# A gated MLP's down-projection with tokens stationary and 512 weight columns streamed, and a last norm by rows

## Chip, cores and metric

The kernel runs on all 8 cores of one Trainium2 chip. Each core works out 256 of the 2,048 tokens (one block of 128 from the front of the sequence, one from its end) and nothing is exchanged between cores. The metric is the device time in microseconds of the slowest core.

## The reference

One layer of a decoder trunk and a final norm, all in float32, with 1,024 features:

```python
h = rmsnorm(x, norm1_g)
proj = h @ w_in                       # a gating part, q/k/v, a pooling part
y = concat([y_a, y_b, y_c])           # chunked gate, stick-breaking attention, pool mixer
y = rmsnorm(y as 16 heads of 64, mix_norm_g)
x = x + y @ w_o
h = rmsnorm(x, norm2_g)
# conv_gated_ffn: z = h @ w_up (2 x 2816 columns), causal convolution of width 3, then
x = x + (silu(g) * u) @ w_down        # w_down is 2816 x 1024
return rmsnorm(x, final_g)            # x * rsqrt(mean(x * x) + 1e-6) * final_g
```

## The kernel before

Features lie on the partitions and tokens on the columns, in chunks of 128 features. A core's own tokens are two blocks of 128, each with two halo tokens ahead of it for the convolution: 260 columns (`TOK`), of which 256 are its own (`OWN`). Every float32 product is made of three float32r products: each operand is split into a high part (ScalarE rounds it, `high_...`) and a low part (VectorE or GpSimd subtracts, `low_...`), and `split_products` issues high x high, high x low and low x high on TensorE (lines 214 to 216).

The order on each engine is written out by hand, with semaphores between the engines. Within one engine instructions run in program order. After the attention come these stages:

- Head norms. Squares of the mixed outputs (`square_y`, line 1165), sums by head (`sum_heads`, line 2026, with a column of ones per head), means on VectorE (`head_means`, lines 1559 and 1560), the power -1/2 on GpSimd (`inverse_heads`, lines 892 and 893), a copy that spreads each value over 64 columns (`spread_heads`, lines 1568 and 1569), and transposes that bring it to the feature layout (`turn_heads`, line 2047). It is done in four groups of two chunks, and the two token blocks and the two halos are separate instructions: four to each step of `BLOCK_ROWS`.
- Output projection (`output`), residual (`add_residual`, line 1681), and the splits of its result. The raw loads of w_o and of w_up are issued by SyncE.
- Up-projection: 44 steps `up(i)` of 24 matmuls, 128x128 weights against 260 columns, into six banks in turn. A step needs its weights split: ScalarE rounds them (`high_up`, line 1238), and the low part is made by VectorE for the numbers in `DVE_UP` (line 1674) and by GpSimd for the others (line 967). The norm of its input is applied behind it: while `up(0)` to `up(2)` run, the sums of squares are taken (line 2140), inverted on GpSimd (line 978), spread by VectorE (line 1707) and transposed into the bank `y_acc` (line 2172); ScalarE copies that to `rstd2` (line 1253), with which VectorE scales every bank (`scale_z`, line 1713). Then follow the three taps of the convolution, SiLU, the gate, and the split of the gated chunk (`high_g`, `low_g`). `up(i)` from 6 on waits until the bank of `up(i - 6)` is free.
- Down-projection: for each of 8 chunks of output features 22 chunks of the hidden width, w_down's 128x128 blocks stationary and the 256 gated tokens moving. w_down comes in 16 pieces of 128x1408 into four half slots (`load_down`, line 751) and is split by `high_d` (line 1281) and `low_d` (line 1741), with room for two output chunks.
- End: for each output chunk VectorE adds the residual (line 1762), ScalarE squares (line 1303) and scales by the gain (line 1305), GpSimd sums the squares over chunks (line 963). After the last chunk come the sum over partitions, the mean (line 1768), the power (line 985), a spread copy (line 1770), two transposes (line 2194), four multiplies of 128x512 (line 1775) and four stores (line 768).

```python
for dc in range(KD):                  # down-projection, TensorE, 8 output chunks
    for f in range(NF):               # 22 chunks of the hidden width
        mm = split_products(pe, down_bank(dc)[:, 0:OWN],
                            [(hi[:, f], lo[:, f], m["g_hi"][:, f], m["g_lo"][:, f])], ...)
```

## Time and profile before

| | |
|---|---|
| median of three runs | 590.1 us (589.86 to 629.05) |
| the profiled execution | 572.58 us |
| its span, slowest core | 570.9 us (cores: 568.0 to 570.9) |
| mean granted clock of TensorE, core 4 | 0.985 of full |
| busy: TensorE, VectorE, ScalarE, GpSimd | 96%, 69%, 55%, 52% |
| bytes moved by the DMA queues | 80.2 MB, 140 GB/s |

Busy times are of one profiled execution on its slowest core. Matmuls are pipelined: one lasts 0.28 us and more in the profile, while the next one starts much earlier, so the distance of starts says what one costs. "PEclk" is the clock that was granted to TensorE, as a share of full speed. The DMA queue of SyncE (SP) carries all loads and stores. An idle time shown in brackets is that of the engine ahead of the instruction, with what ended it.

### The profile page before, as it was taken

Reading aid. Unit: us, or ns where it says so; the run is one execution under the profiler, and the core shown is the slowest. Engines: PE = TensorE matmul, PEld = TensorE weight load, DVE = VectorE, ACT = ScalarE, POOL = GpSimd, SP = SyncE. Lnnn points to the kernel's source line nnn. Section 1 sums busy time; section 2 is a strip of 40 time slices with the busy share of each in tenths; the row PEclk is TensorE's granted clock in tenths of the full one; section 3 lists DMA queues with packets and bytes.
Section 4 is the critical chain, followed back from the end, with each engine's and each line's share of the span. In section 5 each row is a group of like instructions: output and inputs, shape, how many; then the busy total and the mean of one; then the engine's idle time right before and its main releaser. Section 6 shows DMA issues by size and latency. Waiting matters only on the chain.

```text
span 570.9 us, 11151 instructions; the slowest of 8 cores (568.0 to 570.9 us)
## 1 busy us (share of the span) xinstructions
PE 550.4 (96%) x4140; PEld 522.4 (92%) x4140; DVE 394.4 (69%) x678; ACT 315.6 (55%) x594; POOL 296.7 (52%) x319
## 2 busy tenths in 40 slices
PE   7999999999999999999999999989999999999994
PEld 6898899999999899998998879989999999999993
DVE  2979968695766798677678976766667766655432
ACT  5776575353544565564456745537665666534420
POOL 4633678351415366483544585639988888301110
PEclk9999999999999999999999979989999999999997
DMA  8986945353443516132134134745774756045502
GB/s 226 329 269 171 226 131 126 97 113 106 101 121 79 144 53 133 56 78 55 34 79 149 38 103 138 241 148 194 248 235 160 272 170 208 1 141 170 199 1 73
DMA packets 34740, 80.18 MB, mean 140 GB/s; under 512 B 6528, under 2 KB 15104, under 8 KB 34560
## 3 DMA queue, kind: packets, MB, share of 16 engines
q1 hardware_dynamic: 34688, 79.49, 48.4%
q8 instruction: 33, 0.54, 0.4%
q14 instruction: 19, 0.16, 0.1%
HBM read 68.45 MB, written 1.05 MB: 122 GB/s over the span
## 4 chain that ended last, share of the span: by engine, by line
PE 73%; DVE 9%; issue 7%; POOL 4%; ACT 3%; DMA 2%; SPq 1%; POOLq 0%; DVEq 0%; ACTq 0%
PE proj L214 11%; PE proj L216 11%; PE proj L215 11%; PE turned L214 6%; PE turned L216 6%; PE turned L215 6%; PE z L214 4%; PE z L216 3%; PE z L215 3%; PE z L1863 3%; PE turned L1884 3%; POOL gate L844 2%; DMA w_raw<-in_w_first 2%; PE y_acc L1903 1%; DVE x_lo L1686 1%
## 5 line engine op out<-in xcount | busy, mean ns | idle before, releaser
L967 POOL TENSOR_TENSOR up_lo<-up_raw,up_hi 128x1024 fp32r<-128x1024 f32 x28 | 68.1, 2442 | 21.8 <-ACT up_hi L1238 21.6
L214 PE MATMUL proj<-x_hi,wk_hi 128*128 128x256 f32 x256 | 74.4, 291 | 0.8 <-DVE wk_lo L1323 0.8
L215 PE MATMUL proj<-x_lo,wk_hi 128*128 128x256 f32 x256 | 72.3, 283 | 0.0
L216 PE MATMUL proj<-x_hi,wk_lo 128*128 128x256 f32 x256 | 72.3, 283 | 0.0
L838 POOL COPY carry<-keep 128x2 f32<-128x2 f32 (+1 forms) x56 | 10.4, 187 | 95.8 <-DVE keep L1399 52.7
L214 PE MATMUL proj<-wv_hi,x_hi 128*128 128x512 f32 x128 | 52.3, 409 | 0.0
L216 PE MATMUL proj<-wv_hi,x_lo 128*128 128x512 f32 x128 | 50.2, 392 | 0.0
L214 PEld LDWEIGHTS proj<-x_hi,wk_hi 128*128 128x128 f32 x256 | 48.8, 191 | 1.4 <-DVE wk_lo L1323 1.1
L215 PE MATMUL proj<-wv_lo,x_hi 128*128 128x512 f32 x128 | 49.9, 390 | 0.0
L215 PE MATMUL turned<-g_lo,wd_hi 128*128 128x256 f32 x176 | 49.5, 282 | 0.0
L216 PE MATMUL turned<-g_hi,wd_lo 128*128 128x256 f32 x176 | 49.5, 281 | 0.0
L214 PE MATMUL turned<-g_hi,wd_hi 128*128 128x256 f32 x176 | 49.5, 281 | 0.0
L794 POOL TENSOR_TENSOR x_lo<-x_raw,x_hi 128x512 fp32r<-128x512 f32 x30 | 39.6, 1325 | 17.9 <-ACT x_hi L1019 17.9
L215 PEld LDWEIGHTS proj<-x_lo,wk_hi 128*128 128x128 f32 x256 | 48.9, 191 | 0.0
L216 PEld LDWEIGHTS proj<-x_hi,wk_lo 128*128 128x128 f32 x256 | 48.8, 191 | 0.0
L1418 DVE TENSOR_TENSOR att<-turned,att 128x512 fp32r<-128x512 f32 x48 | 32.3, 674 | 14.4 <-ACT att L1091 14.4
L844 POOL TENSOR_TENSOR gate<-keep,gate 128x512 f32<-128x512 f32 (+1 forms) x36 | 41.0, 1140 | 0.0
L1080 ACT ACTIVATE gate<-z 128x512 f32<-128x512 f32 (+1 forms) x36 | 20.6, 571 | 36.3 <-PE z L1863 34.0
L1741 DVE TENSOR_TENSOR wd_lo<-wd_raw,wd_hi 128x1408 fp32r<-128x1408 f32 x16 | 28.3, 1805 | 12.9 <-ACT wd_hi L1281 12.9
L214 PE MATMUL z<-x_hi,up_hi 128*128 128x260 f32 x128 | 36.5, 285 | 0.0
L215 PE MATMUL z<-x_lo,up_hi 128*128 128x260 f32 x128 | 36.1, 282 | 0.0
L216 PE MATMUL z<-x_hi,up_lo 128*128 128x260 f32 x128 | 36.0, 282 | 0.0
(322 smaller groups left out, 1911.4 us busy)
## 6 DMA issues: line engine op xcount, KB each, us to landing
up_raw<-in_w_up SPq DMA_DIRECT2D x30, 512.0 KB, 5.7
wd_raw<-in_w_down SPq DMA_DIRECT2D x16, 704.0 KB, 5.8
x_raw<-in_x_tiles SPq DMA_DIRECT2D x28, 256.0 KB, 3.7
x_tok<-in_x_tokens SPq DMA_DIRECT2D x14, 512.0 KB, 4.4
up_raw_more<-in_w_up SPq DMA_DIRECT2D x14, 512.0 KB, 4.3
w_raw<-in_w_first SPq DMA_DIRECT2D x11, 512.0 KB, 9.1
k_t<-k_hi SPq DMA_DIRECT2D x32, 128.0 KB, 2.4
k_t<-k_lo SPq DMA_DIRECT2D x32, 128.0 KB, 2.4
```

Of the source, the lines that this page charges most:

```text
L214: pe.matmul(out, sh, mh, start=first and i == 0, stop=False)
L215: pe.matmul(out, sh, ml, start=False, stop=False)
L216: mm = pe.matmul(out, sl, mh, start=False, stop=last and i == n - 1)
L794: pool.tensor_tensor(x_low(X)[:, ks, 0:w], x_raw(X, q), x_high(X)[:, ks, 0:w].bitcast(F32), ALU.subtract).then_inc(xlo_done, 1)
L838: pool.tensor_copy(carry_of(n), m["keep"][0:r, n % RING, 0:w, 0]).then_inc(carried, 1)
L844: pool.tensor_tensor(g, m["keep"][0:r, n % RING, 0:w, 1:TW + 1], g, ALU.mult).then_inc(weighted, 1)
L967: pool.tensor_tensor(m["up_lo"][:, i % 4], up_raw(i).rearrange("p (k f) -> p k f", k=KD), m["up_hi"][:, i % 4].bitcast(F32), ALU.subtract) ...
L1080: act.activation(m["gate"][0:r, n % RING, 0:w], zz, ACT.Sigmoid).then_inc(gate_done, 1)
L1418: dve.tensor_tensor(att_columns(r, 1, own), turned[r % 2][:].rearrange("p (c t) -> p c t", t=P), att_columns(r, 0, own).bitcast(F32), ALU. ...
L1741: dve.tensor_tensor(m[f"wd_lo{dc % 2}"][:, fs], m["wd_raw"][:, dc % 2].rearrange("p (f d) -> p f d", f=NF)[:, fs], m[f"wd_hi{dc % 2}"][:, ...
L1863: mm = pe.matmul(out, m["q_t"][:, h, a, own], k_t[T % 2][:, h], start=a == 0, stop=a == 1)
L1884: mm = pe.transpose(bank[:, (2 * c + x) * P:(2 * c + x + 1) * P], gate[:, x, keys], ident[:])
```

## The change

- Down-projection: the gated tokens are stationary, 128 at a time, and 512 columns of w_down move. The output has tokens on the partitions; its 1,024 columns are made as two halves of 512, each with two banks (one for each token block). w_down comes as 22 pairs of 128x1024, loaded into three raw slots and split into ten slots (`WD_SLOTS`). Of the last four pairs first all products of block 0 are made, then those of block 1.
- Residual: `turn_residual` transposes x2 into the banks ahead of the products, eight transposes for the first half (behind `up(4)`), eight for the second (between the halves).
- Last norm: ScalarE squares each bank with a sum over its row, and the power is one value for each token. The gain comes as a row that is broadcast over the partitions.
- Head norms: the halo tokens of both blocks are one block of four rows, and the power is one instruction for each group.
- Up-projection: `up(3)` is moved ahead of the transposes of the inverse norm, `high_up(6)` ahead of ScalarE's copy of them, and the low part 5 goes from GpSimd to VectorE, ahead of the spread copy.

The core of the diff:

```diff
-DVE_UP = (0, 2, 4)
+DVE_UP = (0, 2, 4, 5)
...
+DW = 512
+NPAIR = NF // 2
+NPAIRS = 2 * NPAIR
+WD_SLOTS = 10
+WD_RAWS = 3
+LAST_PAIRS = 4
...
+HEAD_ROWS = [P] * NBLK + [NHALO]
...
-        def down_bank(dc):
-
-            return turned[dc % 2]
+        def down_bank(half, b):
+
+            return turned[b] if half else (y_acc, misc)[b]
+
+        def wd_home(p, part):
+
+            s, name = p % WD_SLOTS, "hi" if part == 0 else "lo"
+            if s < 4:
+                return m[f"wd_{name}_a"][:, s]
+            return m[f"wd_{name}_b"][:, s - 4] if s < 6 else m[f"wd_{name}_c"][:, s - 6]
...
+                    sp.wait_ge(w_split, W_END)
+                    sp.dma_start(m["g_bc"][:], io["g_final"].to_broadcast([P, D])).then_inc(gf_loaded, 16)
...
-            def load_down(dc, part):
-                if dc >= 2:
-                    sp.wait_ge(wd_split, 2 * (dc - 2) + part + 1)
-                cs = slice(part * NF // 2 * P, (part + 1) * NF // 2 * P)
-                sp.dma_start(m["wd_raw"][:, dc % 2, cs], io["w_down"][dc][:, cs]).then_inc(wd_loaded[2 * (dc % 2) + part], 16)
+            def load_down(p):
+                if p >= WD_RAWS:
+                    sp.wait_ge(wd_split, p - WD_RAWS + 1)
+                sp.dma_start(m["wd_raw"][:, p % WD_RAWS], io["w_down"][p // NPAIR, p % NPAIR]).then_inc(wd_loaded[p % WD_RAWS], 16)
...
+            for p in range(4, NPAIRS):
+                load_down(p)
+            sp.wait_ge(out_left, 1)
+            sp.wait_ge(out_right, 1)
+            sp.dma_start(io["out"][0], m["y_out"][:, 0]).then_inc(out_stored, 16)
+            sp.wait_ge(out_left, 2)
+            sp.dma_start(io["out"][1][:, 0:DW], m["y_out"][:, 1, 0:DW]).then_inc(out_stored, 16)
+            sp.wait_ge(out_right, 2)
+            sp.dma_start(io["out"][1][:, DW:D], m["y_out"][:, 1, DW:D]).then_inc(out_stored, 16)
+            sp.wait_ge(out_stored, 48)
...
-                pool.wait_ge(head_mean, 3 * g + 3)
-                for b in range(BPT):
-                    pool.tensor_tensor(m["y_stat"][:, 1, b, cols], m["y_stat"][:, 0, b, cols], m["minus_half"][:, 0:w], ALU.pow).then_inc(head_pow, 1)
-                pool.tensor_tensor(m["y_stat_halo"][:, 1, :, cols], m["y_stat_halo"][:, 0, :, cols], m["minus_half"][0:HALO, 0:NBLK * w].rearrange("p (b c) -> p b c", b=NBLK), ALU.pow).then_inc(head_pow, 1)
+                pool.wait_ge(head_mean, 2 * g + 2)
+                if g == 0:
+                    pool.wait_ge(stat_ready, 1)
+                pool.tensor_tensor(m["y_stat"][:, 1, :, cols], m["y_stat"][:, 0, :, cols], m["minus_half"][:, 0:3 * w].rearrange("p (b c) -> p b c", b=NBLK + 1), ALU.pow).then_inc(head_pow, 1)
...
-            for dc in range(KD - 1):
-                sum_squares(dc, x3_squared, x3_summed, slice(0, OWN))
-            pool.wait_ge(mean3_done, 1)
-            pool.tensor_tensor(m["x3_stat"][:, 1, 0:2], m["x3_stat"][:, 0, 0:2], m["minus_half"][:, 0:2], ALU.pow).then_inc(pow3_done, 1)
+            for b in range(NBLK):
+                pool.wait_ge(mean3_done, b + 1)
+                pool.tensor_tensor(m["x3_stat"][:, 4, b:b + 1], m["x3_stat"][:, 3, b:b + 1], m["minus_half"][:, 0:1], ALU.pow).then_inc(pow3_done, 1)
...
-            for i in range(2, 6):
+            for i in range(2, 7):
...
+            def high_d(p):
+                act.wait_ge(wd_loaded[p % WD_RAWS], 16 * (p // WD_RAWS + 1))
+                if p == 4:
 
                     act.wait_ge(wu_split_dve, len(DVE_UP))
                     act.wait_ge(wu_split_pool, len(POOL_UP))
-                if dc >= 2:
-                    act.wait_ge(down_done, dc - 1)
-                fs = slice(part * NF // 2, (part + 1) * NF // 2)
-                act.activation(m[f"wd_hi{dc % 2}"][:, fs], m["wd_raw"][:, dc % 2].rearrange("p (f d) -> p f d", f=NF)[:, fs], ACT.Copy).then_inc(wd_high, 1)
+                if p == 6:
+                    act.wait_ge(up_done, 2 * NF)
+                if p == 2 * WD_SLOTS:
+                    act.wait_ge(down_done, NBLK)
+                elif p >= WD_SLOTS:
+                    act.wait_ge(pair_used, p - WD_SLOTS + (0 if p > 2 * WD_SLOTS else 1))
+                act.activation(wd_home(p, 0), m["wd_raw"][:, p % WD_RAWS], ACT.Copy).then_inc(wd_high, 1)
+
+            def square_out(half, b):
+
+                act.wait_ge(down_done, 2 * half + b + 1)
+                act.activation(m["x3_sq"][:, b], down_bank(half, b)[:], ACT.Square, scale=D ** -0.5,
+                               accum_out=m["x3_stat"][:, half, b:b + 1]).then_inc(x3_squared, 1)
+
+            def finish_left(b):
+
+                act.wait_ge(x3_gained, b + 1)
+                act.wait_ge(pow3_done, b + 1)
+                left = m["y_out"][:, b, 0:DW]
+                act.activation(left, left, ACT.Copy, scale=m["x3_stat"][:, 4, b:b + 1]).then_inc(out_left, 1)
...
+            for p in range(6, NPAIRS - 1):
+                high_d(p)
+            square_out(0, 0)
+            square_out(0, 1)
+            high_d(NPAIRS - 1)
+            square_out(1, 0)
+            finish_left(0)
+            square_out(1, 1)
+            finish_left(1)
...
+            low_up(5)
...
+            def low_d(p):
+                dve.wait_ge(wd_high, p + 1)
+                dve.tensor_tensor(wd_home(p, 1), m["wd_raw"][:, p % WD_RAWS], wd_home(p, 0).bitcast(F32), ALU.subtract).then_inc(wd_split, 1)
+
+            def gain_left(b):
+
+                dve.wait_ge(x3_squared, b + 1)
+                if b == 0:
+                    dve.wait_ge(gf_loaded, 16)
+                dve.tensor_scalar(m["x3_stat"][:, 2, b:b + 1], m["x3_stat"][:, 0, b:b + 1], 1.0, EPS, ALU.mult, ALU.add)
+                dve.tensor_tensor(m["y_out"][:, b, 0:DW], down_bank(0, b)[:], m["g_bc"][:, 0:DW], ALU.mult).then_inc(x3_gained, 1)
+
+            def finish_right(b):
+
+                dve.wait_ge(x3_squared, NBLK + b + 1)
+                dve.wait_ge(x3_gained, b + 1)
+                dve.tensor_tensor(m["x3_stat"][:, 3, b:b + 1], m["x3_stat"][:, 1, b:b + 1], m["x3_stat"][:, 2, b:b + 1], ALU.add).then_inc(mean3_done, 1)
+                dve.wait_ge(pow3_done, b + 1)
+                dve.scalar_tensor_tensor(out=m["y_out"][:, b, DW:D], in0=down_bank(1, b)[:], scalar=m["x3_stat"][:, 4, b:b + 1], in1=m["g_bc"][:, DW:D],
+                                         op0=ALU.mult, op1=ALU.mult).then_inc(out_right, 1)
...
+            for p in range(4, NPAIRS - 1):
+                low_d(p)
+            gain_left(0)
+            gain_left(1)
+            low_d(NPAIRS - 1)
+            finish_right(0)
+            finish_right(1)
...
+            def turn_residual(half, b):
+
+                for q in range(4):
+                    pe.matmul(down_bank(half, b)[:, q * P:(q + 1) * P], own_block(m["x2"][:, 4 * half + q], b), ident[:],
+                              is_transpose=True, start=q == 0, stop=False)
+
+            def down(p, blocks):
+
+                half = p // NPAIR
+                pe.wait_ge(wd_split, p + 1)
+                for e in range(2):
+                    f = 2 * (p % NPAIR) + e
+                    if half == 0:
+                        pe.wait_ge(g_split, f + 1)
+                    cols = slice(e * DW, (e + 1) * DW)
+                    for b in blocks:
+                        tokens = slice(b * P, (b + 1) * P)
+                        mm = split_products(pe, down_bank(half, b)[:], [(m["g_hi"][:, f, tokens], m["g_lo"][:, f, tokens], wd_home(p, 0)[:, cols], wd_home(p, 1)[:, cols])],
+                                            first=False, last=f == NF - 1)
+                        if f == NF - 1:
+                            mm.then_inc(down_done, 1)
+                return mm
...
             up(2)
+            up(3)
             pe.wait_ge(spread2_done, 2)
             for b, w in enumerate(BLOCK_ROWS):
                 mm = pe.transpose(own_block(y_acc[:, 0:TOK], b), m["x2_spread"][:, b] if b < NBLK else m["x2_spread_halo"][:, b - NBLK], ident[0:w, 0:w])
             mm.then_inc(bc2_done, 1)
-            for i in range(3, 2 * NF):
+            for i in range(4, 2 * NF):
                 up(i)
-            for dc in range(KD):
-                if dc >= 2:
-                    pe.wait_ge(x3_done, dc - 1)
-                else:
-
-                    pe.wait_ge(g_split, NF - 2)
-                    pe.wait_ge(conv_done, 2 * NF - 4)
-                hi, lo = m[f"wd_hi{dc % 2}"], m[f"wd_lo{dc % 2}"]
-                for f in range(NF):
-                    if f % (NF // 2) == 0:
-                        pe.wait_ge(wd_split, 2 * dc + 1 + f // (NF // 2))
-                    if dc == 0:
-                        pe.wait_ge(g_split, f + 1)
-                    mm = split_products(pe, down_bank(dc)[:, 0:OWN], [(hi[:, f], lo[:, f], m["g_hi"][:, f], m["g_lo"][:, f])], first=f == 0, last=f == NF - 1)
-                mm.then_inc(down_done, 1)
-            sum_last(x3_squared, x3_summed, 80, NBLK)
-            pe.wait_ge(spread3_done, 1)
-            for b in range(BPT):
-                mm = pe.transpose(y_acc[:, b * P:(b + 1) * P], m["x2_spread"][:, b], ident[:])
-            mm.then_inc(bc3_done, 1)
+                if i == 4:
+                    pe.wait_ge(x2_done, KD)
+                    pe.wait_ge(rstd2_done, 1)
+                    turn_residual(0, 0)
+                    pe.wait_ge(mean2_done, 3)
+                    turn_residual(0, 1)
+            for p in range(NPAIR - 1):
+                down(p, (0, 1)).then_inc(pair_used, 1)
+            down(NPAIR - 1, (0, 1))
+            pe.wait_ge(g_split, NF - 2)
+            pe.wait_ge(conv_done, 2 * NF - 4)
+            turn_residual(1, 0)
+            turn_residual(1, 1)
+            down(NPAIR, (0, 1)).then_inc(pair_used, 1)
+            for p in range(NPAIR + 1, NPAIRS - LAST_PAIRS):
+                down(p, (0, 1))
+            for b in range(NBLK):
+                for p in range(NPAIRS - LAST_PAIRS, NPAIRS):
+                    down(p, (b,))
...
-        "w_down": a["w_down"][0].reshape(NF, P, KD, P).transpose(2, 1, 0, 3).reshape(KD, P, NF * P),
+        "w_down": a["w_down"][0].reshape(NPAIR, 2, P, 2, DW).transpose(3, 0, 2, 1, 4).reshape(2, NPAIR, P, 2 * DW),
```

## Rows read from the trace of the kernel before

**Rows 1.** The page of core 4: its head, and busy time of each engine.

```profile
span 570.9 us, 11151 instructions; the slowest of 8 cores (568.0 to 570.9 us)
PE 550.4 (96%) x4140; PEld 522.4 (92%) x4140; DVE 394.4 (69%) x678; ACT 315.6 (55%) x594; POOL 296.7 (52%) x319
```

**Rows 2.** Stretches: busy us (and count) of PE, PEld, DVE, ACT, POOL, PEclk, DMA.

```profile
334.00:336.00 2.00, 2.00 (x6) 1.52 (x6) 1.93 (x4) 0.67 (x2) 2.00 (x3) 0.50 0.00 0
...
500.00:520.00 20.00, 20.00 (x171) 20.00 (x170) 11.56 (x11) 8.10 (x10) 1.14 (x2) 1.00 0.45 148
```

**Rows 3.** A down-projection matmul over its stage; the timeline of the V projection's stream.

```profile
L214 PE MATMUL turned<-g_hi,wd_hi x176: 277/282/283, 498.2 to 560.5; 128*128 128x256 f32 x176
...
155.31 0.40 PE L215 MATMUL proj<-wv_lo,x_hi 128*128 128x512 f32 x1
...
157.62 0.39 PE L216 MATMUL proj<-wv_hi,x_lo 128*128 128x512 f32 x1
```

**Rows 4.** Timeline of PE: head-norm transposes (start, duration).

```profile
344.37 0.38 PE L2047 MATMUL y_acc<-ident,head_spread 128*128 128x128 f32 x2
...
344.89 0.44 PE L2047 MATMUL proj<-ident,head_spread 128*128 128x128 f32 x2
```

**Rows 5.** Groups by form (busy us, mean ns, idle before), and landing of w_down's loads.

```profile
L1370 DVE SCALAR_TENSOR_TENSOR v_t<-proj,rcol,v_t 128x512 fp32r<-128x512 f32 x16 | 11.8, 736 | 13.3 <-ACT v_t L1059 13.3
...
L1081 ACT ACTIVATE z<-z 128x512 f32<-128x512 f32 x32 | 19.1, 597 | 0.0
...
L1594 DVE TENSOR_TENSOR wo_lo<-wo_raw,wo_hi 128x1024 fp32r<-128x1024 f32 x3 | 3.6, 1215 | 0.0
...
DMA to landing us min/median/max: 4.4/5.8/9.3
```

**Rows 6.** Timeline behind the last product, and the stores by line.

```profile
561.11 0.42 DVE L1762 TENSOR_TENSOR x<-turned,x 128x256 f32<-128x256 f32 x1 [7.49 <-PE turned L216]
...
562.67 0.16 DVE L1768 TENSOR_SCALAR x_stat<-misc 128x2 f32<-128x2 f32 x1 [1.15 <-PE misc L2140]
562.91 0.72 POOL L985 TENSOR_TENSOR x_stat<-x_stat,minus_half 128x2 f32<-128x2 f32 x1 [8.04 <-DVE x_stat L1768]
563.67 0.29 DVE L1770 COPY x_spread<-x_stat 128x256 f32<-128x256 f32 x1 [0.84 <-POOL x_stat L985]
...
L768 SPq DMA_DIRECT2D out<-y_out x4: 333/338/348, 565.5 to 567.3; - x4
```

**Rows 7.** Timeline of PE and POOL in the head norms.

```profile
329.04 1.38 PE L2026 MATMUL misc<-head_sel,y_sq 128*128 128x2 f32 x16
...
331.42 0.62 PE L2047 MATMUL z<-ident,head_spread 128*128 128x128 f32 x2 [0.33 <-DVE head_spread_halo L1569]
...
330.46 1.97 POOL L892 TENSOR_TENSOR y_stat<-y_stat,minus_half 128x4 f32<-128x4 f32 x2
332.41 1.63 POOL L893 TENSOR_TENSOR y_stat_halo<-y_stat_halo,minus_half 2x8 f32<-2x8 f32 x1
```

**Rows 8.** Timeline at the start of the up-projection; the last row is core 2.

```profile
374.97 2.44 DVE L1707 COPY x_spread<-x_stat 128x256 f32<-128x256 f32 x1 [1.49 <-POOL x_stat_halo L979]
...
377.66 0.44 PE L2172 MATMUL y_acc<-ident,x_spread 128*128 128x128 f32 x2 [1.81 <-DVE x_spread_halo L1708]
...
379.49 0.42 PE L214 MATMUL turned<-x_hi,up_hi 128*128 128x260 f32 x1
...
382.52 0.39 PE L216 MATMUL turned<-x_hi,up_lo 128*128 128x260 f32 x1
...
386.19 7.22 POOL L967 TENSOR_TENSOR up_lo<-up_raw,up_hi 128x1024 fp32r<-128x1024 f32 x3 [8.93 <-ACT up_hi L1238]
...
387.41 1.05 ACT L1238 ACTIVATE up_hi<-up_raw 128x1024 fp32r<-128x1024 f32 x1
...
388.65 0.39 PE L214 MATMUL z<-x_hi,up_hi 128*128 128x260 f32 x1
...
388.52 0.39 PE L214 MATMUL z<-x_hi,up_hi 128*128 128x260 f32 x1 [1.48 <-POOL up_lo L967]
```

139 lines of the change are left out of this document (54 added, 85 removed).

## The prediction

> **What bounds the kernel now.** I read the page first. All eight cores lie within 0.5% of each other, so core 4, the slowest, stands for the program, and its TensorE (PE) is busy for 96% of the span [rows 1]. As matmuls are pipelined, that alone proves little; the stretches show where it is true. From 500 us on PE never rests and has the full clock, with VectorE (DVE), ScalarE (ACT) and GpSimd (POOL) far below their limits [rows 2]. It rests around 377 us and behind 561 us. So there are four places to cost: the down-projection (498.2 to 561 us), the tail behind it, the head norms (318 to 350 us), and the start of the up-projection (373 to 395 us).
>
> **Down-projection.** Before, 8 output chunks x 22 chunks of the hidden width x 3 products = 528 matmuls of 256 columns. They start 118.7 ns apart, (560.5 - 498.2) / 525 [rows 3]: 62.7 us. After, 22 x 2 halves x 2 token blocks x 3 = 264 matmuls of 512 columns. The kernel has such a stream already, tokens stationary and 512 weight columns moving, in the V projection: ten starts cover 157.62 - 155.31 = 2.31 us, 231 ns each [rows 3]. 264 x 0.231 = 61.0 us: doubling the width saves 1.7 us, no more. I take this row, as it is the same form. The lower bound is pure streaming, 512 columns at 2.4 GHz, 213 ns: 56.3 us; the upper one twice the narrow step, 62.7.
> The Trainium skill (TensorE: Matmul & The Clock Gate, Back-to-back issue gap) states a start-to-start time of N / 2.4 ns plus 2.5 ns. By it the two streams would take 528 x 109.2 ns = 57.7 us and 264 x 215.8 ns = 57.0 us. The rows are 10 and 15 ns above the rule, and go before it.
> The residual is no longer added by DVE but turned into the banks by 16 transposes of 128x128. Two such and two of the halo hold PE from 344.37 to 344.89, 0.13 us each [rows 4]; eight cost 8 x 0.13 = 1.05 us. The second eight lie between the halves, on the path: +1.05. The first eight are costed below. The stage: -1.7 + 1.05 = -0.65 us.
> PE is fed in pairs of 128x1024 raw weights, each worth 12 x 0.231 = 2.77 us of products. ACT rounds one in 1.05 us [rows 8] and DVE takes the low part in 1.2 us [rows 5], 2.25 us in a row. With three raw slots and a landing of 5.8 us, the median of the 704 KB pieces [rows 5], a pair comes every (5.8 + 2.25) / 3 = 2.7 us. That is level with PE, but ten slots of split weights give a lead: pairs 0 to 3 are split under the up-projection, pair 4 some 4.8 us into the stage (DVE reaches it behind the last gated chunk), wanted at 11. From there three pairs cost a landing and 2.25 us: pair 7 at 4.8 + 8.05 = 12.9 us, wanted at 19.4; pair 16 at 37, wanted at 45.4. The slack of 6 to 8 us hides it: no cost. The new waits for used slots (pair 20 waits for the whole first half) open ten pairs, some 28 us, ahead; queued behind them on ACT are only the first half's squares and pair 21, due 20 us later.
>
> **Tail.** Before: the last product is out at 561.11 us, then residual add, square, sums on PE, mean, power, spread, two transposes, four multiplies and four stores to 570.9: 9.8 us [rows 6]. After, for the second token block (the first is finished under the second's 24 matmuls, 5.5 us): the square with its row sum on ACT, 0.60 us as for the same shape from PSUM [rows 5]; the sum's own cost is in no row, I take nothing, and a second pass of 0.6 us as the bound. Then add 0.16, power 0.72 [rows 6], and the product with scale and gain on DVE 0.74, as the V projection's form [rows 5]. Five hand-overs of 0.05 us (562.91 + 0.72 to 563.67 is one) make 0.25. The last store was issued at 567.3, 3.6 us from the end; up to 0.25 us go for the left half's store ahead of it in SP's queue. Sum 0.60 + 0.16 + 0.72 + 0.74 + 0.25 + 3.85 = 6.3 us: -3.5 us (bounds -2.9 and -3.8).
>
> **Head norms.** PE does not rest from 331.4 to 371, so what it no longer issues is gained. The halo rows of both blocks go in one transpose instead of two: 8 fewer, 1.05 us [rows 4]. The sums fall from 16 matmuls to 12 a time; 16 take 1.38 us, so 0.34 each time, 0.68 for the two on the path. The 0.33 us rest at 331.42 goes: POOL's powers, two of 1.0 and one of 1.63 us, become one of 12 elements a row; from 4 elements in 1.0 and 8 in 1.63 I extend to 2.3 instead of 3.6 us [rows 7]. ACT's second square costs some 0.25 us where PE does not wait for it. Together -2.0 us. Bounds: nothing, if another engine's chain holds the stage, and -4, if PE also keeps its clock (it was at half [rows 2]).
>
> **Start of the up-projection.** PE rested 1.81 us at 375.85 for the spread of the inverse norms, whose copy took 2.44 us beside a POOL subtraction, against 0.29 us for the same shape alone [rows 6, 8]. The change puts up(3) ahead of this wait, 24 x 0.12 = 2.88 us of cover, and gives DVE the low part of number 5 ahead of the copy. That takes 1.2 to 2.7 us from 373.5, the copy is done by 376.8, and PE asks at 378.73. POOL's next part starts only when ACT has rounded number 6, at 376.9. That rounding now lies ahead of the rstd copy on ACT, but is through 2.4 us before it is due. So the rest goes. Should POOL's part come before the copy, it ends at 379.3 and 0.6 us come back. The Trainium skill (SBUF — State Buffer, SBUF: two separate sides) states that the first holder of the port that DVE and POOL share keeps it for its whole instruction; the 2.44 us agree.
> What is late next? The transposes now follow up(3), at 378.73 instead of 377.66, so rstd and all that hangs on it (scale, taps, silu, ACT's rounding of number 7, POOL's low part 7) come 1.07 us later. Before, rounding 7 ended at 388.46 and low part 7 at 386.19 + 2 x 2.41 = 391.0, and up(7) began at 388.65 + 2.88 = 391.5 [rows 8]. After: rounding 389.5, low part 391.95, up(7) at 391.95, +0.4 us. PE would be there early: up(4) to 382.2, eight residual transposes to 383.25, up(5) and up(6) to 389.0. It rests 2.9 us, and the cover is spent in front of POOL; only the eight transposes ride free in it. Core 2, which kept its clock, shows this chain binding already: 1.48 us rest at 388.5, for POOL [rows 8].
> The clock: behind its 1.81 us rest core 4 ran 15 matmuls 0.216 us apart instead of 0.12, +1.5 us [rows 8]; core 2 did not. The new rest can bring it again, with no slack behind it: half of 1.5, +0.75 us (bounds 0 and 1.5). Together +1.15 us.
> At nothing go two more roundings and low parts under the up-projection (1.05 and 1.2 us once in six steps of 2.88), one low part fewer on POOL, and SP's store and gain issues: all lie beside PE's steps.
>
> **Sum.** -0.65 - 3.5 - 2.0 + 1.15 = -5.0 us, from 572.58 (span 570.9) to 567.6, -0.87%. The three runs' median is 590.1, 3.1% above that execution; I carry the ratio over: 590.1 x 0.9913 = 585.0 us.
>
> **Rivals.** (1) The supply of w_down binds. For: it is level with PE's need, and landings of 9.3 us occur [rows 5]. Against: the slack. It decides from a mean landing of 7.9 us on (13.8 + 4L > 45.4 for pair 16); at 9.3 us pair 19 is ready at 4.8 + 5 x 11.55 = 62.5 instead of 52.3 us: +10.2, 577.8, or 595.5 on the median's scale, slower. (2) The wide stream runs at its pure rate, 264 x 0.213 = 56.3 instead of 61.0 us: 562.9 or 580.1. Against: [rows 3]. The rule of the Trainium skill above would come near this case. (3) The chain behind rstd does not release up(7), so the cover is kept: up(7) at 389.0 and no drop of the clock, 3.65 us more: 563.9 or 581.2. Against: core 2. (4) The tail gives nothing, as the stores hold it: 571.1 or 588.6. Against: 6.2 of its 9.8 us are arithmetic.
>
> **How the numbers follow.** Forecast 0.56, supply 0.12, wide stream 0.10, cover kept 0.12, tail 0.04, others 0.06. The range: its low end is the forecast with (2), the full clock in the heads (-2) and no drop (-0.75), 560.1 or 577; its high end the supply case, 596. 2% is about what a measurement of this kernel can tell from no change. Faster than that (578.3) needs two or three gains together, 0.10; slower (601.9) needs more than the supply case, 0.07; within, 0.83.
>
> **What would show it.** Right: starts 231 ns apart and some 62 us from the first product to the last; no rest at 376 and one or two ahead of up(7), 2.9 us together; powers of 2.3 us; 6.3 us from the last product to the end. Wrong: PE resting for wd_lo (rival 1), starts under 220 ns (rival 2), no rest ahead of up(7) (rival 3).

## The result, and the profile after

| | before | after |
|---|---|---|
| median of 10 runs each, on one chip | 588.29 us | 575.19 us |
| lowest | 574.27 us | 566.93 us |
| ratio of after to before | | 0.9887, 95% interval 0.9845 to 0.9928 |

The change gains 1.1%: more than nothing by the interval, less than 2%. Both kernels have slower executions, in which some cores are granted a lower clock, and the ratio leaves these out; so it is not the ratio of the two medians (0.978), which depend on how many such executions each kernel happened to have. The forecast was a gain of 0.87%, 585.0 us with a range of 577 to 596. The ratio that was forecast (0.9913) lies inside the interval; the median of the changed kernel lies 1.8 us below the range.

In the profiled execution of the changed kernel cores 6 and 7 had a mean granted clock of 0.94, so core 2 is read below, and core 4 where it differs. The list of spans and granted clocks:

```profile
core 2: 562.5 us, clock 0.990
core 3: 563.3 us, clock 0.996
core 4: 567.4 us, clock 0.991
...
core 7: 578.0 us, clock 0.942
```

Cut into stages, each from one start to the next (for before the median of the eight cores; core 4 was the slowest):

| stage, us | before, median | before, core 4 | after, core 2 | after, core 4 |
|---|---|---|---|---|
| last attention product to up(0): head norms, output projection | 34.3 | 34.6 | 30.8 | 33.5 |
| up(0) to the first down product | 132.7 | 132.7 | 133.0 | 133.9 |
| first down product to its last result being read | 62.9 | 62.9 | 61.9 | 61.9 |
| from there to the end | 9.6 | 9.8 | 6.1 | 6.1 |

**Down-projection.** Timeline of PE on core 2 at the stage's begin, between the halves and at its end (start, duration, line, tiles). It answers to [rows 3]:

```profile
494.52 0.39 PE L221 MATMUL y_acc<-wd_hi_a,g_hi 128*128 128x512 f32 x1
...
524.66 0.39 PE L223 MATMUL misc<-wd_hi_a,g_lo 128*128 128x512 f32 x1
524.89 1.03 PE L2214 MATMUL turned<-ident,x 128*128 128x128 f32 x8
525.68 0.48 PE L221 MATMUL turned<-wd_hi_a,g_hi 128*128 128x512 f32 x1
...
555.98 0.40 PE L223 MATMUL turned<-wd_hi_a,g_lo 128*128 128x512 f32 x1
```

132 products lie between 494.52 and 524.89: 0.230 us each, the pitch of the V stream. The eight residual transposes hold PE from 524.89 to 525.68, 0.79 us. From the first to the last product it is 61.46 us, and nothing in between waits: every `wd_lo` is there in time.

**Tail.** Timeline of core 2 behind the last product, all engines and SP's queue; it answers to [rows 6]:

```profile
556.41 0.60 ACT L1317 ACTIVATE x_sq<-turned 128x512 f32<-128x512 f32 x1 [3.23 <-PE turned L223]
556.90 0.19 ACT L1317 ACTIVATION_READ_ACCUMULATOR x_sq<-turned 128x1 f32 x1
557.13 0.16 DVE L1794 TENSOR_TENSOR x_stat<-x_stat 128x1 f32<-128x1 f32 x1 [3.98 <-ACT x_sq L1317]
557.37 0.55 POOL L1010 TENSOR_TENSOR x_stat<-x_stat,minus_half 128x1 f32<-128x1 f32 x1 [5.01 <-DVE x_stat L1794]
557.96 0.75 DVE L1796 SCALAR_TENSOR_TENSOR y_out<-turned,x_stat,g_bc 128x512 f32<-128x512 f32 x1 [0.67 <-POOL x_stat L1010]
558.02 0.72 ACT L1325 ACTIVATE y_out<-y_out,x_stat 128x512 f32<-128x512 f32 x1 [0.92 <-POOL x_stat L1010]
...
558.76 0.34 SPq L791 DMA_DIRECT2D out<-y_out  x1
559.44 0.33 SPq L793 DMA_DIRECT2D out<-y_out  x1
```

One square, one add, one power and one product are left, 6.1 us with the store, where this core had 9.1 before and core 4 had 9.8. Both halves of the output are ready at 558.74, but the second store is issued 0.68 us behind the first.

**Head norms.** Timeline of PE and POOL on core 2; it answers to [rows 7]:

```profile
329.02 1.33 PE L2070 MATMUL misc<-head_sel,y_sq 128*128 128x2 f32 x12
330.28 0.75 PE L1947 MATMUL y_acc<-att,v_t 128*128 128x260 f32 x4
330.86 1.05 PE L2092 MATMUL z<-ident,head_spread 128*128 128x128 f32 x6
331.84 2.02 PE L2057 MATMUL proj<-y_sb,comb 128*128 128x260 f32 x8
...
331.70 2.27 POOL L918 TENSOR_TENSOR y_stat<-y_stat,minus_half 128x12 f32<-128x12 f32 x1 [0.64 <-DVE y_stat L1603]
```

PE no longer rests ahead of the transposes (0.33 us before), and the power of 12 elements takes 2.27 us. Twelve sums still take 1.26 us (329.02 to 330.28). In the kernel before, on core 4, the product behind the sixteen sums of [rows 7] began at 330.35:

```profile
330.35 0.74 PE L1903 MATMUL y_acc<-att,v_t 128*128 128x260 f32 x4
```

That is 1.31 us behind 329.04. Four narrow sums fewer saved 0.05 us, not 0.34. Now the clock. The stretch from 330 to 342 us, columns as in [rows 2]; first after on core 2, then after on core 4, then before on core 4:

```profile
330.00:342.00 12.00, 12.00 (x86) 10.26 (x86) 9.15 (x23) 5.52 (x11) 5.59 (x3) 1.00 0.45 139
```

```profile
330.00:342.00 12.00, 12.00 (x66) 9.54 (x66) 8.61 (x22) 6.41 (x12) 5.00 (x4) 0.72 0.34 97
```

```profile
330.00:342.00 12.00, 11.67 (x68) 9.06 (x68) 8.89 (x24) 5.24 (x9) 9.25 (x8) 0.72 0.29 87
```

With the same granted clock of 0.72 the stage gained 1.1 us on core 4 (34.6 to 33.5). Cores 0, 2, 3 and 5 kept the full clock of 2.4 GHz; they need 30.5 to 31.0 us, another 2.5 to 3 less. Before, one core of eight kept it, core 5, and it needed 33.5 us all the same, as PE rests more there. Besides the 0.32 us ahead of the first transposes, which core 4 has too, three rests stand in its timeline:

```profile
334.98 0.44 PE L2047 MATMUL turned<-ident,head_spread 128*128 128x128 f32 x2 [0.34 <-DVE head_spread_halo L1569]
336.61 0.36 PE L214 MATMUL z<-y_hi,wo_hi 128*128 128x260 f32 x1 [0.39 <-DVE y_lo L1579]
343.26 0.44 PE L2047 MATMUL y_acc<-ident,head_spread 128*128 128x128 f32 x2 [0.68 <-DVE head_spread_halo L1569]
```

That is 1.73 us of rest in all, against none on cores 0, 2 and 5 of the changed kernel and 0.22 us on core 3. So between cores at full clock the head norms gained 2.5 to 3.0 us (33.5 to 30.5 or 31.0), and between cores at 0.72 they gained 1.1: at the lower clock PE takes longer and hides the rests that the change removes.

**Start of the up-projection.** Timeline of core 2, all engines; it answers to [rows 8]:

```profile
369.47 1.20 DVE L1716 TENSOR_TENSOR up_lo<-up_raw_more,up_hi 128x1024 fp32r<-128x1024 f32 x1
369.62 1.62 POOL L1004 TENSOR_TENSOR x_stat<-x_stat,minus_half 128x2 f32<-128x2 f32 x1 [1.29 <-DVE x_stat_halo L1747]
371.94 0.29 DVE L1750 COPY x_spread<-x_stat 128x256 f32<-128x256 f32 x1 [1.27 <-POOL x_stat_halo L1005]
374.63 0.38 PE L2241 MATMUL y_acc<-ident,x_spread 128*128 128x128 f32 x2
...
383.31 0.36 PE L221 MATMUL z<-x_hi,up_hi 128*128 128x260 f32 x1 [1.27 <-DVE g_lo L1776]
384.31 1.05 ACT L1266 ACTIVATE up_hi<-up_raw 128x1024 fp32r<-128x1024 f32 x1
385.44 7.25 POOL L993 TENSOR_TENSOR up_lo<-up_raw,up_hi 128x1024 fp32r<-128x1024 f32 x3 [9.89 <-ACT up_hi L1266]
387.87 0.39 PE L221 MATMUL z<-x_hi,up_hi 128*128 128x260 f32 x1 [1.45 <-POOL up_lo L993]
```

The rest ahead of the transposes is gone, and the spread copy is back at 0.29 us. Two rests come instead, 1.27 us ahead of up(6) and 1.45 us ahead of up(7), 2.72 us together (forecast: 2.9, all ahead of up(7)). The first is not the wait that was forecast: up(6) waits for the bank of up(0), which `low_g(0)` on DVE sets free. The second is: ACT's rounding of number 7 starts at 384.31, and POOL's low part behind it ends when up(7) starts. From up(2) to up(8) it is 22.05 us on every core, against 21.6 to 21.9 before.

### The profile page after: what moved, and what is told of

The parts are those of the page before. It is cut to its first block, busy times and chain, and to the rows that moved or that the text cites. A ratio compares the mean times of both kernels' runs of the same rounds, so it can differ in the third digit from the quotient of the medians.

```text
span 578.0 us, 10573 instructions; the slowest of 8 cores (562.4 to 578.0 us)
## 1 busy us (share of the span) xinstructions
PE 561.4 (97%) x3858; PEld 523.4 (91%) x3858; DVE 388.0 (67%) x671; ACT 315.7 (55%) x598; POOL 282.6 (49%) x305
## 3 DMA queue, kind: packets, MB, share of 16 engines
HBM read 68.97 MB, written 1.05 MB: 121 GB/s over the span
## 4 chain that ended last, share of the span: by engine, by line
PE 85%; issue 5%; DVE 4%; ACT 2%; POOL 2%; DMA 2%; SPq 1%; POOLq 0%; DVEq 0%; ACTq 0%
PE proj L221 13%; PE proj L222 12%; PE proj L223 12%; PE turned L221 5%; PE turned L222 5%; PE turned L223 5%; PE z L221 5%; PE z L222 4%; PE z L223 4%; PE z L1907 3%; PE turned L1928 3%; DMA w_raw<-in_w_first 2%; PE y_acc L1947 2%; PE y_acc L1944 1%; POOL gate L869 1%
## 5 line engine op out<-in xcount | busy, mean ns | idle before, releaser
L221 PE MATMUL proj<-x_hi,wk_hi 128*128 128x256 f32 x256 | 77.1, 301 | 0.0
L222 PE MATMUL proj<-x_lo,wk_hi 128*128 128x256 f32 x256 | 75.1, 293 | 0.0
L223 PE MATMUL proj<-x_hi,wk_lo 128*128 128x256 f32 x256 | 75.1, 293 | 0.0
L221 PEld LDWEIGHTS proj<-x_hi,wk_hi 128*128 128x128 f32 x256 | 52.6, 205 | 0.3
L222 PEld LDWEIGHTS proj<-x_lo,wk_hi 128*128 128x128 f32 x256 | 52.6, 206 | 0.0
L223 PEld LDWEIGHTS proj<-x_hi,wk_lo 128*128 128x128 f32 x256 | 52.6, 205 | 0.0
L222 PE MATMUL proj<-wv_lo,x_hi 128*128 128x512 f32 x128 | 52.5, 410 | 0.0
L819 POOL TENSOR_TENSOR x_lo<-x_raw,x_hi 128x512 fp32r<-128x512 f32 x30 | 38.8, 1296 | 21.9 <-ACT x_hi L1044 21.9
L845 POOL TENSOR_TENSOR k_lo<-k_raw,k_hi 128x512 fp32r<-128x512 f32 x16 | 22.2, 1389 | 28.7 <-ACT k_hi L1072 28.6
L1487 DVE TENSOR_TENSOR y_sb<-y_sb,y_acc 128x260 f32<-128x260 f32 x56 | 23.4, 417 | 17.1 <-PE y_acc L1947 13.2
L1266 ACT ACTIVATE up_hi<-up_raw 128x1024 fp32r<-128x1024 f32 x30 | 31.5, 1053 | 3.2 <-PE turned L223 3.2
```

What stands on the lines that cost most here:

```text
L221: pe.matmul(out, sh, mh, start=first and i == 0, stop=False)
L222: pe.matmul(out, sh, ml, start=False, stop=False)
L223: mm = pe.matmul(out, sl, mh, start=False, stop=last and i == n - 1)
L819: pool.tensor_tensor(x_low(X)[:, ks, 0:w], x_raw(X, q), x_high(X)[:, ks, 0:w].bitcast(F32), ALU.subtract).then_inc(xlo_done, 1)
L845: pool.tensor_tensor(low[:], k_raw(e)[:], high[:].bitcast(F32), ALU.subtract).then_inc(k_split, 1)
L1266: act.activation(m["up_hi"][:, i % 4], up_raw(i).rearrange("p (k f) -> p k f", k=KD), ACT.Copy).then_inc(wu_high, 1)
```

## Experiments

On the chips of these runs even the kernel before takes 586.84 to 590.66 us, and its PE is granted a clock of 0.81 through most of the up-projection (last section). So kernels are compared by their ratio, and by stages. "Stages" below are the four of the table above, medians of the eight cores; "head clock" is the number of cores that show a granted clock of 1.00 from 330 to 342 us.

| run | ratio to before (95%) | stages, us | head clock |
|---|---|---|---|
| c_before | one run | 36.5, 143.0, 62.9, 9.4 | 1 of 8 |
| c_after | 0.9898 (0.9879 to 0.9917) | 31.5, 142.7, 63.3, 6.2 | 6 of 8 |
| e1_heads_old | 0.9944 (0.9924 to 0.9964) | 35.0, 142.5, 63.8, 6.2 | 2 of 8 |
| e2_cover_old | 0.9914 (0.9877 to 0.9951) | 31.5, 142.7, 62.7, 6.2 | 6 of 8 |
| e3_steps_256 | 0.9918 (0.9903 to 0.9934) | 33.7, 142.6, 64.4, 6.2 | 3 of 8 |
| e4_raw2 | one run | 31.5, 140.6, 62.1, 6.2 | 6 of 8 |
| e5_pow3 | one run | 33.6, 143.3, 63.5, 6.2 | 2 of 8 |
| e7_turn_mid | 0.9869 (0.9842 to 0.9896) | 31.4, 140.7, 63.5, 6.2 | 5 of 8 |
| e8_last1 | one run | 32.2, 143.7, 64.4, 6.2 | 4 of 8 |
| e9_residual3 | two runs | 32.6, 143.2, 65.1, 6.2 | 4 of 8 |
| e10_best | 0.9850 (0.9819 to 0.9882) | 32.4, 140.4, 63.4, 5.9 | 4 of 8 |
| e11_best2 | 0.9840 (0.9807 to 0.9873) | 31.5, 140.2, 63.5, 5.8 | 6 of 8 |

c_before, c_after, e7 and e10 ran on one chip, e1 to e4 on a second, e5, e8, e9 and e11 on a third.

**The two kernels again.** Both unchanged, beside the experiments on their chip.

> The kernel before, once more, for a profile on the chip on which the next three run. On the chip of the four experiments so far TensorE was granted only 0.81 to 0.87 of its clock through most of the up-projection, and those kernels needed 141 to 144 us for it instead of 133. Theory A: that is the chip's doing and hits every version alike; where it happens here, it happens in this kernel too. Theory B: it comes from the changed kernel's code; then this kernel keeps the full clock from 400 to 500 us.

> The changed kernel, once more, for a profile beside the kernel before on one chip, with every core undisturbed. By the stages of the first profile: heads 3 to 4 us less where the clock stays up (1 where it drops), start of the up-projection 0.3 us more from up(2) to up(8) (22.05 us), down-projection 61.2 instead of 62.6 us, from the last product's start to the end 6.9 instead of 9.1 to 10.5 us. Together some 7 us, 0.988 of before.

582.21 us against 588.46, a ratio of 0.9898: the gain repeats. By stages it sits in the head norms (-5.0) and the tail (-3.2). The down-projection shows no gain in the median here, as its granted clock was 0.98 on cores 0 to 3 (62.5 to 62.8 us) and 0.95 on cores 4 to 7 (63.7 to 63.9), where the kernel before had 1.00 on cores 0 to 5 (62.9); the last section comes back to that.

**Old head norms.** Only the head norms go back to four blocks, three powers and sixteen sums a time.

```diff
-pool.tensor_tensor(m["y_stat"][:, 1, :, cols], ..., ALU.pow)
+for b in range(BPT):
+    pool.tensor_tensor(m["y_stat"][:, 1, b, cols], ..., ALU.pow)
+pool.tensor_tensor(m["y_stat_halo"][:, 1, :, cols], ..., ALU.pow)
```

> The changed kernel with the head norms of before (four small products and transposes to each step, three powers to each group). In the changed kernel the cores at full clock reach the first matmul of the up-projection 30.6 to 31.0 us after the last product of the attention, against 33.2 to 34.9 us before; 2.0 us had been forecast. Theory A: this stretch is short because of the head part alone, its removed instructions and the half clock that it no longer brings. Then it is again 33 to 35 us here, with the granted clock at half for some 4 to 6 us behind 330 us on most cores, and the span is 3 to 4 us longer than the changed kernel's. Theory B: the stretch differs for another reason (the loads, the place of the gain's load, the state of the chip): it stays at 30.6 to 31 us.

The ratio rises to 0.9944, and the first stage to 33.6 to 36.3 us on the eight cores (median 35.0 against 31.5 of c_after), as Theory A had it; the other stages do not move beyond their clock. So the head norms carry about half of the whole gain. The rest ahead of the first transposes is back (core 0):

```profile
331.51 0.54 PE L2087 MATMUL z<-ident,head_spread 128*128 128x128 f32 x2 [0.33 <-DVE head_spread_halo L1607]
```

**Three powers, new layout.** The halo stays one block of four rows; only the power is made in three instructions again.

```diff
-pool.tensor_tensor(m["y_stat"][:, 1, :, cols], ..., ALU.pow)
+for b in range(NBLK + 1):
+    power = pool.tensor_tensor(m["y_stat"][:, 1, b, cols], ..., ALU.pow)
```

> The changed kernel with GpSimd's power of each head-norm group in three instructions of 4 elements a row (before: two of 4 and one of 8 on two rows) instead of one of 12; sums, transposes and everything else as changed. In the changed kernel it took 31.2 to 31.5 us from the attention's last product to the first up-projection matmul on the cores that keep their clock, 34 with a clock drop; in the version with the old head norms 33.6 to 36.3. Theory A (the merged power releases the first transposes before TensorE asks, and so also spares the half clock): three powers of 1 us bring back a rest ahead of the first head transposes, more cores drop to half clock, and the stretch grows by 1 us or more. Theory B (the removed TensorE instructions are the gain): within 0.5 us of the changed kernel at the same clock.

Timeline of core 6, which kept its clock, POOL and PE:

```profile
327.21 15.59 POOL L919 TENSOR_TENSOR y_stat<-y_stat,minus_half 128x4 f32<-128x4 f32 x12
...
335.75 0.36 PE L221 MATMUL z<-y_hi,wo_hi 128*128 128x260 f32 x1 [0.33 <-DVE y_lo L1623]
```

POOL is busy for 15.6 us with twelve powers of four elements (eight take 1.00 us, the others 1.3 to 2.6), where four of twelve elements take 2.27 us each. The rest that Theory A expected ahead of the first transposes does not come back; PE pays 0.33 us ahead of the output projection. It needs 31.9 to 32.1 us on the two cores with full clock, against 31.2 to 31.5 on those of c_after: some 0.6 us more. On the six others the clock fell and the stage took 33.0 to 34.4. With the old layout as well, cores at full clock needed 33.6 and 34.6 us (e1, cores 4 and 5) and 34.2 (c_before, core 4). So of the gain at full clock the one power is worth some 0.6 us; the other 2 us or so come with the halo rows in one block, which takes instructions from PE and from DVE and with them the rests for `head_spread_halo`.

Put together: with the old layout and the old powers (before, c_before, e1) 4 of 24 cores kept the clock in the heads; with the changed head norms (after without cores 6 and 7, and nine more profiles) 48 of 78 did. On one chip it was 1 of 8 (c_before) and 6 of 8 (c_after). The rest of 0.9 us near 329 us is there in those that kept it (c_after core 2) as in those that did not (after core 4). That the changed head norms keep the clock more often is shown. That it is the one power is not: e5 kept it on 2 of 8 cores, e8, e9 and e11 on the same chip on 4, 4 and 6, which is little to go by. What tips a single core is not shown either, as cores of one run with the same instructions go either way.

**Old cover.** `up(3)` goes back behind the transposes, number 6 is rounded and low part 5 made where they were.

```diff
-DVE_UP = (0, 2, 4, 5)
+DVE_UP = (0, 2, 4)
...
-            for i in range(2, 7):
+            for i in range(2, 6):
...
-            up(3)
             pe.wait_ge(spread2_done, 2)
```

> The changed kernel with the start of the up-projection in the old order: the transposes of the inverse norm ahead of up(3), ScalarE's rounding of number 6 behind its copy of them, low part 5 on GpSimd. Theory A (the chain behind the inverse norm sets up(7), so the cover was spent in front of GpSimd): the rest of 1.8 us ahead of the transposes is back, the rests ahead of up(6) and up(7), 1.3 and 1.4 us in the changed kernel, are gone or shorter, and from the first up to the first down matmul it takes 132.5 to 133.5 us where the clock stays up, as in the changed kernel (133.0), although eight residual transposes (0.8 us) now have less rest to hide in. Theory B (the cover was a true gain of 1.8 us, given back to the eight transposes and something else): the stage is 134.5 us or more.

Timeline of PE, core 0:

```profile
373.35 0.44 PE L2239 MATMUL y_acc<-ident,x_spread 128*128 128x128 f32 x2 [1.50 <-DVE x_spread_halo L1750]
...
384.31 0.39 PE L221 MATMUL z<-x_hi,up_hi 128*128 128x260 f32 x1 [0.63 <-POOL up_lo L993]
```

The two rests together are 2.13 us, against 2.72 with the moved `up(3)`. From up(2) to up(8) it takes 21.44 us on the four cores that keep the clock behind the first rest, and 22.2 to 22.5 on the others, against 22.05 on all cores of c_after. So Theory A holds, and moving `up(3)` bought nothing: it is 0.6 us worse where the clock holds and 0.1 to 0.4 better where it falls. The eight residual transposes ride free in the rest ahead of up(6), which shrinks from 1.48 us in c_before to 0.63.

**Steps of 256 columns.** Tokens stay stationary, but each 512-column product is made as two of 256.

```diff
-mm = split_products(pe, down_bank(half, b)[:], [(..., wd_home(p, 0)[:, cols], ...)])
+for c in (0, DW // 2):
+    part = slice(e * DW + c, e * DW + c + DW // 2)
+    mm = split_products(pe, down_bank(half, b)[:, c:c + DW // 2], [(..., wd_home(p, 0)[:, part], ...)])
```

> The changed kernel with each product of the down-projection issued as two of 256 columns, so 528 matmuls with tokens stationary instead of 264. Nothing else is changed. Theory A: a step costs what its columns cost plus about 12 ns, whichever operand is stationary. Starts are 119 ns apart and the stage takes 528 x 0.119 + 0.8 = 63.6 us instead of 61.2: +2.4 us. Theory B: the weight load of each step, or the change of what is stationary, is what matters (each stationary block is now loaded twice): starts move away from 119 ns by more than 5 ns, 3 us or more in the stage.

First and last product on core 2:

```profile
506.41 0.28 PE L221 MATMUL y_acc<-wd_hi_a,g_hi 128*128 128x256 f32 x1
...
570.49 0.28 PE L223 MATMUL turned<-wd_hi_a,g_lo 128*128 128x256 f32 x1
```

(64.08 - 0.79) / 527 = 120.1 ns a step on all cores, within 1.1 ns of Theory A; the stage takes 64.4 us against 61.9. The width of 512 is thus worth 2.5 us against narrow steps of the same form. Against the kernel before it is 1.0 us, as that kernel had steps of 118.7 ns and no transposes.

**Two raw slots.**

```diff
-WD_RAWS = 3
+WD_RAWS = 2
```

> The changed kernel with two raw slots for w_down instead of three. The median landing of its 512 KB pieces is 4.2 us. Theory A (the supply has slack): a pair comes every (4.2 + 2.25) / 2 = 3.2 us against 2.77 us of products, 0.45 us behind a pair; from pair 6 to 19 that is 6 us, about what the lead covers: the stage stays within 1 us of 61.2. Theory B (the supply was just enough): TensorE rests ahead of pairs in the second half, 3 us or more in all.

Timeline of PE on core 6, the worst:

```profile
559.70 0.50 PE L221 MATMUL turned<-wd_hi_a,g_hi 128*128 128x512 f32 x1 [1.86 <-DVE wd_lo_a L1780]
...
562.82 0.50 PE L221 MATMUL turned<-wd_hi_a,g_hi 128*128 128x512 f32 x1 [1.45 <-DVE wd_lo_a L1780]
```

Five cores still run the stage in 61.9 to 62.4 us; cores 4, 6 and 7 take 63.4 to 65.7, with 1.2, 3.3 and 1.6 us of rest, all for `wd_lo`. Theory A holds on five cores and Theory B, in part, on three. So the supply is near its limit with two slots, and the third one is what keeps rival 1 away: in the eleven other profiles of this stage, all with three slots, no core rests for `wd_lo`.

**Sixteen more transposes** between the halves, of the same kind, into banks that are free by then.

```diff
+for again in range(2):
+    for b in range(NBLK):
+        for q in range(4):
+            pe.matmul(z[b][:, q * P:(q + 1) * P], own_block(m["x2"][:, 4 + q], b), ident[:], is_transpose=True, ...)
```

> The changed kernel with the eight residual transposes between the halves made three times; the two extra sets go to banks that nobody reads. This prices them: 16 more transposes. In the first profile eight took 0.79 us from the first to the next product, 0.1 us each, against 0.13 forecast. Expected: the down-projection stage grows by 16 x 0.1 = 1.6 us (2.1 us by the forecast's price).

Timeline of PE, core 2:

```profile
539.45 1.91 PE L2259 MATMUL z<-ident,x 128*128 128x128 f32 x16
541.19 1.04 PE L2214 MATMUL turned<-ident,x 128*128 128x128 f32 x8
541.99 0.48 PE L221 MATMUL turned<-wd_hi_a,g_hi 128*128 128x512 f32 x1
```

1.74 us for sixteen and 0.80 for eight: 0.11 and 0.10 us each, not 0.13. They lie wholly on the path.

**Blocks alternate to the end.** Only the last pair, not the last four, is done block by block.

```diff
-LAST_PAIRS = 4
+LAST_PAIRS = 1
```

> The changed kernel with only the last pair instead of the last four made block by block. The second block's products behind the first block's end are then 6 matmuls, 1.4 us, instead of 24, 5.5 us. Theory A (the first block's finish, some 3.5 us of square, power, two multiplies and its store, needs that cover): the end comes 1.5 to 2.5 us later behind the last product's start, 8.4 to 9.4 us instead of 6.9. Theory B (the two finishes overlap on different engines anyhow): less than 0.7 us.

Timeline of core 2: the last product, and the square of the second block.

```profile
570.55 0.40 PE L223 MATMUL turned<-wd_hi_a,g_lo 128*128 128x512 f32 x1
...
571.83 0.58 ACT L1317 ACTIVATE x_sq<-turned 128x512 f32<-128x512 f32 x1
```

The square starts 1.28 us behind the last product, not 0.43 (556.41 - 555.98), as ACT first finishes the left half of block 0: +0.85 us. The work behind it still takes 6.0 to 6.3. The longer cover is worth 0.85 us: more than Theory B had (0.7), and about half of what Theory A had at the least (1.5).

**Transposes inside up(3), and number 7 rounded early.** Now the theory of the start is put to use: `up(3)` still covers the spread copy, but the transposes no longer wait for its end, and ACT rounds number 7 ahead of its part in the convolution.

```diff
+                if i == 0:
+                    high_up(7)
-                if 7 <= i + 4 < 2 * NF:
+                if 8 <= i + 4 < 2 * NF:
...
+                    if i == 3 and k == 3:
+                        turn_inverse()
```

> The changed kernel with the four transposes of the inverse norm put into the middle of up(3), behind its third chunk (they write another bank), and with ScalarE's rounding of number 7 put behind its first tap instead of its fourth. Theory A (the chain from the inverse norm to up(6) and up(7) holds TensorE, as read from the 1.3 and 1.45 us rests): the copy is ready some 0.6 us into up(3), so the chain starts 1.8 us earlier, number 7 is ready long before it is wanted, both rests go, and from up(2) to up(8) it takes 6 x 2.88 + 0.5 + 0.8 = 18.6 to 19.5 us instead of 22.05: 2.5 to 3.4 us less than the changed kernel. Theory B (another wait stands behind these two, as GpSimd's next low parts): the gain is under 1 us and a rest appears ahead of up(8) or up(9).

On its chip 580.18 us against 582.21 of c_after (ratios 0.9869 and 0.9898; the intervals overlap). From up(2) to up(8) it is 19.9 us, not 22.05: 2.1 us less where Theory A had 2.5 to 3.4. Both rests are gone, but, as in Theory B, a new one has come ahead of up(8), for the next low part (core 2):

```profile
389.59 0.39 PE L221 MATMUL turned<-x_hi,up_hi 128*128 128x260 f32 x1 [0.89 <-POOL up_lo L993]
```

**The left half's store from ACT's queue**, on top of that.

```diff
-            sp.wait_ge(out_left, 2)
-            sp.dma_start(io["out"][1][:, 0:DW], ...)
+            act.wait_ge(out_left, 2)
+            act.dma_start(io["out"][1][:, 0:DW], ...)
```

> As the run before, and the store of the second block's left half is issued by ScalarE behind its own multiply instead of by SP. In the changed kernel the two last stores were issued at 558.76 and 559.44, 0.68 us apart, on one queue, with both halves ready at 558.74. Theory A (the issues stand behind each other): both go within 0.1 us and the end comes 0.6 us sooner, 6.3 us behind the last product's start instead of 6.9. Theory B (the landing of the last bytes sets the end, whoever issues them): no change, 6.8 to 7.0 us.

Timeline of core 0, the two queues:

```profile
569.98 0.34 SPq L791 DMA_DIRECT2D out<-y_out  x1
...
570.01 0.38 ACTq L1352 DMA_DIRECT2D out<-y_out  x1
```

Both stores go out within 0.03 us, and the tail takes 5.8 to 5.9 us, 0.3 less, half of what Theory A had; in the time (580.20 us) this can't be told from e7.

**Number 8 rounded early too.**

```diff
-                if i == 0:
-                    high_up(7)
+                if i in (0, 2):
+                    high_up(7 + i // 2)
```

> The version with the transposes inside up(3), number 7 rounded early and the left store on ScalarE's queue, and in addition number 8 rounded behind the third tap instead of the fifth. That version had one rest left, 0.9 us ahead of up(8), for GpSimd's low part 8. Theory A (a late rounding is all that is left): the rest shrinks to 0.3 us or less, and from up(2) to up(8) it takes 19.0 to 19.3 us instead of 19.9. Theory B (number 9 is late next): the rest moves to up(9), and nothing is won over the whole stage.

The rest of 0.89 ahead of up(8) is gone on all cores, but on four of them 0.4 us of rest now stand ahead of up(9), for its low part, as Theory B had it; from up(2) to up(8) it is 18.9 to 19.1 us on six cores and 19.4 on two. The time is 580.29 us on its chip, the ratio 0.9840, against 0.9850 of e10: the microsecond can't be told apart. Both e10 and e11 beat the kernel before; against the changed kernel e11's interval lies clear of that of c_after, e10's just overlaps it (0.9882 and 0.9879).

## Why the prediction was right, and where it missed

- **What bounds the kernel, and the four places:** right. On core 2 the four stages add up to -7.7 us, and the span fell by 7.5. On core 4 they give -4.7 of a fall of 3.5, as its attention ended 1.2 us later; its up-projection is 1.1 us longer, 0.8 of it a rest for `x_lo` in up(0), which the forecast did not have.
- **Pitch of the wide stream:** right, 0.230 us for the 0.231 taken from the V projection. Rival 2, the pure rate, did not come. The Trainium skill's formula for the warm gap of a single product (TensorE: Matmul & The Clock Gate, Back-to-back issue gap) gives 215.8 ns; the stream shows 230.
- **Residual transposes:** the direction held, the size missed: 0.79 us instead of 1.05 for the second eight. The price of 0.13 came from a group with two halo transposes and half empty operands in it. With it the stage was forecast at -0.65 and came at -1.0.
- **Supply of w_down:** right, with more slack than was forecast. w_down's pieces landed in 4.9 us in the median on core 2, not 5.8; pair 7 was split 10.7 us into the stage and pair 16 at 33.2, where 12.9 and 37 were forecast, 9 and 12 us ahead of need. The experiment with two slots shows what the third one is for.
- **Tail:** right in sum, 9.8 to 6.1 us on core 4 for 9.8 to 6.3. Within it two terms stood against each other: the accumulator's read, taken at nothing, is an instruction of its own of 0.19 us (of which 0.11 lie beside the square), and the second store goes out 0.68 us behind the first instead of at most 0.25 (with the stores on two queues the tail was 0.3 us shorter); the power took 0.55 instead of 0.72, and less than 3.6 us went by behind the last store, which left 559.44 and ended 3.1 us later.
- **Head norms:** here the forecast failed in size, and one step of it is wrong: that PE does not rest behind 331.4 us and gains only what it no longer issues. That is so on core 4, which was read and whose clock was at half there, and not on core 5, whose clock was full. Term by term: the sums gave 0.05 us a time, not 0.34, for the narrow sums fewer cost almost nothing; six transposes take 0.98 us (330.86 to 331.84), where the eight small and large ones before took 1.16 on a core with full clock, so two fewer save 0.09 each and not 0.13; the rest of 0.33 went. 4 x 0.18 + 2 x 0.05 + 0.33 = 1.15 us, and 1.1 is what core 4 shows at a clock of 0.72, not 2.0. At full clock 1.41 us of further rests go (core 5 before: 0.34, 0.39 and 0.68), which makes 2.56 us, and 2.5 to 3.0 were measured; these rests were in no term. The clock, put at nothing with -4 as the bound, was kept on four of six cores: on core 2 both together make -4.1. The 2.0 us thus lie between two cases that the forecast did not tell apart, and the median of the cores gained 3.4.
- **Start of the up-projection:** the rest at 376 goes and 2.7 us of rest come instead, as forecast, and 1.45 of them stand ahead of up(7) for POOL. The other 1.27 stand ahead of up(6), which the forecast let start early; that wait for the bank of up(0) was missed, though it hangs on the same inverse norm. The clock term of +0.75 did not come, on any core; what is left is +0.4 us in the stage on core 2. One effect was not foreseen: with low part 5 on DVE from 369.47 to 370.67, POOL's power took 1.62 us for two elements, against 0.72 in [rows 6]. up(3) covered it. The Trainium skill (SBUF — State Buffer, SBUF: two separate sides) has DVE and GpSimd exclude each other for a whole instruction; the power that ends 0.57 us behind DVE's end agrees with it.
- **Sum and scale:** on core 2 the span went from 570.0 to 562.5 us, on core 4 from 570.9 to 567.4; the forecast of -5.0 lies between a core that keeps its clock and one that doesn't. The runs' ratio of 0.9887 is 6.5 us of 574, 1.5 more than forecast, and the head norms' median is 1.4 more; that the two match suggests the cause, it does not prove it. The range missed the median of the changed kernel on its low side: 588.29 x 0.9887 is 581.6 us and would lie inside, so what the median shows beyond that is the spread of the ten executions and not the change.

## What to carry to other kernels

Price a doubled width by the pitch of a stream of the same form in the same trace: 0.230 us for 512 columns, 0.120 for 256, so the doubling is worth some 4%, not the half of the instruction count. Before moving work ahead of a wait as cover, follow the chain behind that wait to the next thing PE needs; here `up(3)` only carried the rest from the spread copy to up(6) and up(7), and the gain came only when the transposes and POOL's input were made earlier. And where the slowest core runs a stage at half clock, read it on a core with the full clock too: there PE rested 1.7 us instead of 0.3, and taking those rests away is what gained 2.5 to 3 us instead of 1.1.
